# Hybrid decoder layer: order of the first loads and of one signal in the merge stage, place of one transpose job in the attention

**Profile.** One profiled execution on the slowest core, in us unless ns is written; L12 is line 12 of the kernel. 1 busy time (PEld: TensorE's weight loads), 2 busy tenths in 40 slices (PEclk: granted clock), 3 DMA queues, 4 the chain that ended last, 5 costly groups with the idle time before them and its releaser, 6 DMA issues. The chain is left out here.

```text
span 3991.7 us, 46238 instructions
## 1 busy us (share of the span) xinstructions
PE 3782.6 (95%) x16521; PEld 2293.6 (57%) x16523; DVE 1669.4 (42%) x4258; ACT 920.0 (23%) x1784; POOL 423.7 (11%) x594
## 2 busy tenths in 40 slices
PE   8999988999999996999999999499999999997999
PEld 4555555555555553444444444287888888886444
DVE  1111125566666564878778778500000000001444
ACT  1111123444444452011101111011111111111332
POOL 1111133121112210000000000000000000000121
PEclk9999997999999997999999999689999999998999
DMA  4111116000000004111111111459465477575332
GB/s 155 48 48 48 42 42 226 6 12 6 11 6 12 11 12 170 39 38 43 54 38 48 49 45 36 153 198 333 173 236 197 151 255 274 195 275 202 112 114 97
DMA packets 184554, 419.80 MB, mean 105 GB/s; under 512 B 12789, under 2 KB 49145, under 8 KB 184472
## 3 DMA queue, kind: packets, MB, share of 16 engines
q1 hardware_dynamic: 153592, 310.08, 22.2%
q10 hardware_dynamic: 18080, 62.40, 4.0%
q0 software_dynamic: 12800, 46.27, 3.3%
HBM read 330.71 MB, written 88.01 MB: 105 GB/s over the span
## 5 line engine op out<-in xcount | busy, mean ns | idle before, releaser
L1475 DVE SCALAR_TENSOR_TENSOR conv_acc<-conv_in,conv_tapsT,conv_acc 128x128 f32<-128x128 f32 x1920 | 511.9, 345 | 0.0
L464 PE MATMUL a_Z<-w_proj,a_hT 128*128 128x512 f32 (+1 forms) x1280 | 505.4, 556 | 0.7 <-ACT a_hT L341 0.7
L1380 PE MATMUL d_G<-w_merge,d_hT 128*128 128x512 f32 x1024 | 448.7, 596 | 0.0
L464 PEld LDWEIGHTS a_Z<-w_proj,a_hT 128*128 128x128 f32 x1280 | 242.5, 190 | 252.9 <-issue 237.9
L1802 PEld LDWEIGHTS e_GT<-e_xT,w_gate 128*128 128x128 f32 x3008 | 345.8, 193 | 23.3 <-issue 23.3
L1802 PE MATMUL e_GT<-e_xT,w_gate 128*128 128x128 f32 x3008 | 346.2, 276 | 0.9 <-DVE e_xT L1846 0.9
L1807 PE MATMUL e_UT<-e_xT,w_up 128*128 128x128 f32 x3008 | 343.6, 275 | 0.0
L1807 PEld LDWEIGHTS e_UT<-e_xT,w_up 128*128 128x128 f32 x3008 | 339.7, 192 | 0.0
L1817 PE MATMUL e_Y<-w_down,e_hT 128*128 128x512 f32 x752 | 335.3, 599 | 0.0
L1380 PEld LDWEIGHTS d_G<-w_merge,d_hT 128*128 128x128 f32 x1024 | 193.7, 192 | 232.6 <-issue 232.6
L1850 DVE TENSOR_TENSOR e_hT<-e_UT,e_siluT 128x512 f32<-128x512 f32 x47 | 32.5, 692 | 646.2 <-PE e_UT L1807 646.2
(11 more groups left out here) (346 smaller groups left out, 4409.6 us busy)
## 6 DMA issues: line engine op xcount, KB each, us to landing
w_gate<-in_w_exp_gate SPq DMA_DIRECT2D x32, 2048.0 KB, 11.4
w_up<-in_w_exp_up SPq DMA_DIRECT2D x32, 2048.0 KB, 16.3
w_down<-in_w_exp_down SPq DMA_DIRECT2D x32, 2048.0 KB, 22.0
y_d<-e_y_rows ACTq DMA_DIRECT2D x47, 512.0 KB, 9.0
y_d<-zero_row SPq DMA_DIRECT2D x4, 4096.0 KB, 29.3
w_proj<-in_w_in SPq DMA_DIRECT2D x4, 2048.0 KB, 15.4
a_x_rows<-in_x SPq DMA_DIRECT2D x16, 512.0 KB, 4.2
hT_d<-a_hT SPq DMA_DIRECT2D x16, 512.0 KB, 2.6
```

Source lines behind the costliest of these rows:

```text
L464: last = nc.tensor.matmul(Z[n][:, 0:m], hT[:, k, :], w[:, k, o:o + m], start=(k == 0), stop=(k == KD - 1))
L1380: last = nc.tensor.matmul(G[b][:, :], hT[:, k, :], K.wm[half][:, k, ts(b, HALF)], start=(k == 0), stop=(k == KD - 1))
L1475: ins = nc.vector.scalar_tensor_tensor(acc[:, k, :], src, cwT[:, k, t:t + 1], acc[:, k, :], ALU.mult, ALU.add)
```

**Old kernel.**

| what | value |
|---|---|
| time, median of 3 runs | 3994.45 us (3988.68 to 3994.56) |
| the profiled execution, its own time and its span | 3993.34 us, 3991.7 us |
| TensorE busy, whole span | 3782.6 us (95%) |
| TensorE busy between 629 and 1544 us (attention) | 874.97 of 915 us, mean granted clock 0.99 |
| VectorE and ScalarE busy in the same stretch | 554.36 and 439.33 us |
| last job of TensorE in the attention ends | about 1544.7 us |
| TensorE busy between 1544 and 1572 us | 0.76 of 28 us, granted clock 0.50 |
| first loads of the merge issued by SyncE | hT 1548.40, oT 1548.78, small loads 1549.25 to 1553.45, second merge weights from 1553.49 us |
| first loads issued by ScalarE | x 1548.33, w_attn 1548.73, w_conv 1549.22, w_o 1549.77 us |
| DMA rate between 1554 and 1587 us | 378 to 414 GB/s |
| TensorE busy between 1630 and 1700 us (merge) | 68.71 of 70 us |

**Computes.**

```python
def layer(x, p, i):
    h = rmsnorm(x, attn_norm_g[i])
    z = h @ w_in[i]                      # q, six K/V groups, gates, GLU input, two merge gates
    attn = nsa(q, kc, vc, k_sel, v_sel, k_win, v_win, nsa_gates, slopes)
    y_a = attn @ w_attn_out[i]
    y_c = silu(layernorm(causal_conv31(glu(z_conv)))) @ w_conv_out[i]
    mg = jax.nn.sigmoid(z[..., OFF_MERGE:] + merge_b[i])
    x = x + (mg[..., :D_MODEL] * y_a + mg[..., D_MODEL:] * y_c) @ w_out[i]
    x = x + hier_moe(rmsnorm(x, ffn_norm_g[i]), ...)   # 32 experts, two for each token
    gate = jax.nn.sigmoid(rmsnorm(x, ple_norm_g[i]) @ w_ple_gate[i] + b_ple_gate[i])
    return x + gate * (p[i] @ w_ple_proj[i])
```

**Patch.** In the attention, the transpose of the second group's window extras, `("Xm", t, 0, 1)`, leaves the end of the filler before tile t and becomes the first entry of the next filler, so that it comes behind the first score chunk of tile t. In the merge, VectorE raises `s_cv` before it waits for the small loads and not after. SyncE loads hT, then the seven small tensors, then oT, and waits for the small ones before it goes on to the second merge weights. ScalarE waits for hT and the small loads before it issues x, w_attn, w_conv and w_o.

```diff
--- before.py
+++ after.py
@@ -705,7 +705,7 @@
 
     def window(t):
         a, b = largest(t, 0, 0), largest(t, 0, 1)
-        return [("Xb", t)] + a + b[:1] + [("Xm", t, 0, 0)] + b[1:] + [("Xm", t, 0, 1)]
+        return [("Xb", t)] + a + b[:1] + [("Xm", t, 0, 0)] + b[1:]
     seq = first(0) + norms(0) + probs(0) + [("blocks", 0), ("taps", 0)] + window(0)
     for t in range(NT):
         more = t + 1 < NT
@@ -716,11 +716,11 @@
         a, b = largest(t, 1, 0), max_jobs(t, 1, 1)
         if more:
             q, c = first(t + 1)[:4], first(t + 1)[4:]
-            filler = a[:2] + q[:2] + a[2:4] + q[2:] + a[4:] + c[:1] + b[:1] + [("Xm", t, 1, 0)] + c[1:]
+            filler = [("Xm", t, 0, 1)] + a[:2] + q[:2] + a[2:4] + q[2:] + a[4:] + c[:1] + b[:1] + [("Xm", t, 1, 0)] + c[1:]
             filler += b[1:4] + norms(t + 1) + b[4:] + probs(t + 1) + [("fin", t, 1, 1), ("blocks", t + 1)]
             filler += [("Xm", t, 1, 1)] + window(t + 1)
         else:
-            filler = a + b[:2] + [("Xm", t, 1, 0)] + b[2:] + [("fin", t, 1, 1), ("Xm", t, 1, 1)]
+            filler = [("Xm", t, 0, 1)] + a + b[:2] + [("Xm", t, 1, 0)] + b[2:] + [("fin", t, 1, 1), ("Xm", t, 1, 1)]
         seq += spread(body, filler)
 
     out, pend, later = [], [], []
@@ -1282,13 +1282,14 @@
             sp.sem_inc(s_zl, 32)
             sp.dma_start(hT[:, :, :].rearrange("p k t -> p (k t)"),
                          K.hT_d[0].rearrange("p k t -> p (k t)")).then_inc(s_hl, 16)
-            sp.dma_start(oT[:, :, :].rearrange("p k t -> p (k t)"),
-                         K.oT_d[0].rearrange("p k t -> p (k t)")).then_inc(s_ol, 16)
             for t, v in ((mb[:, 0, :], K.merge_b[0, 0:D]), (mb[:, 1, :], K.merge_b[0, D:2 * D]),
                          (gain[:, :], K.ffn_norm_g[0]), (lng[:, :], K.conv_norm_g[0]),
                          (lnb[:, :], K.conv_norm_b[0]), (br[:, 0:NG], K.b_router_group[0]),
                          (br[:, NG:NL], K.b_router_expert[0])):
                 sp.dma_start(t, v.partition_broadcast(P)).then_inc(s_c, 16)
+            sp.dma_start(oT[:, :, :].rearrange("p k t -> p (k t)"),
+                         K.oT_d[0].rearrange("p k t -> p (k t)")).then_inc(s_ol, 16)
+            sp.wait_ge(s_c, 16 * 7)
 
             def step(j, now, lag1, lag2):
                 if not now:
@@ -1312,6 +1313,8 @@
 
         @block.scalar
         def _(act):
+            act.wait_ge(s_hl, 16)
+            act.wait_ge(s_c, 16 * 7)
             act.dma_start(xt[:, :], x_view[0]).then_inc(s_xl, 16)
             act.dma_start(wa[:, :, :], K.w_attn_out[0].rearrange("(k p) n -> p k n", p=P)).then_inc(s_wa, 16)
             act.dma_start(wc[:, :, :], K.w_conv_out[0].rearrange("(k p) n -> p k n", p=P)).then_inc(s_wc, 16)
@@ -1539,9 +1542,9 @@
                     wait_if(dve, s_th, 2 * (j - 1))
                     nc.vector.scalar_tensor_tensor(h2[:, :], x2[:, :], rstd[:, 0:1], gain[:, :],
                                                    ALU.mult, ALU.mult).then_inc(s_h2, 1)
+            dve.sem_inc(s_cv, 1)
             dve.sem_inc(s_re, 1)
             dve.wait_ge(s_c, 16 * 7)
-            dve.sem_inc(s_cv, 1)
             lagged(dve, c, step)
```

**Predicted.** The prediction took TensorE to bound both the attention and the merge's start. It summed 12 us (merge) and 6 us (attention) to 18 us off 3994.45, that is 3976.5 us, range 3966 to 3988.

**Outcome.** About level: a run takes 0.39% less time than it did.

The changed kernel took 3978.16 us (median, 3977.45 to 3981.54) against 3994.56 us, a ratio of 0.9961 with a 95% interval from 0.9952 to 0.9971: 16.4 us less. The profiled execution took 3978.76 us, its span is 3977.1 us instead of 3991.7 us.

The account below looks back on a forecast made before the run.

Parts of the forecast that it names:

- The attention's term: Attention: a score chunk of over 1 us covers waits of about 0.9 us; at most 11.1 us go, 6 us counted.
- The merge's term: Start of the merge: earlier signal to TensorE and small loads ahead of the large ones, counted as 12 us.
- the step that failed: Start of the merge: second merge weights start 3 us later, no longer behind the small loads, and land near 1579 us.
- early steps: Start of the merge: first gates about 20 us earlier, VectorE 15 us earlier, convolution output weights landing near 1578 us.
- first gates start: Start of the merge: TensorE computes the first gates as soon as hT lands, about 20 us earlier than 1572.8.
- VectorE starts: Start of the merge: small loads land near 1556 instead of 1571.8 us, so VectorE starts 15 us earlier.
- convolution output weights are there: Start of the merge: these weights start some 7 us later and land near 1578 us, where TensorE already waits.
- second transposes start: Merge: the second transposes, which follow VectorE's convolution, come near 1609 instead of 1621.2 us.
- The rival: Second merge weights land near 1590 us, attention only changes whom it waits for: about 5 us, 3989 us; no separate chance.

**Why the prediction was right in its sum and wrong in both of its terms.**

**Main cause.** The kernel became 16.4 us faster mainly because TensorE, which bounds the attention, no longer stands still while VectorE reduces the last maxima of a tile: its waits for the row of extras that comes of them fell from 11.1 to 1.6 us, and the attention shortened by 12.7 us. With that part of the change alone the kernel took 3981.83 instead of 3993.39 us, 11.6 us less (ratio 0.997, interval 0.9959 to 0.9981). With the merge part alone it took 3993.59 us (ratio 1.0, interval 0.9991 to 1.001). In the traces the start of the merge adds 3.0 us; in the time of the whole kernel that can't be told from none.

**The attention's term: right in mechanism, too small.** The prediction said that a score chunk of over 1 us would cover a wait of about 0.9 us, that 11.1 us could go at most, and that part of it would come back as other waits; it counted 6 us. The attention shortened by 12.7 us (941.99 to 929.31), more than the prediction held possible. Other traces bear this out: 927.31 us with the attention's part alone, 941.54 us with the merge part alone. One boundary between tiles, before the change (timeline, TensorE and VectorE):

```profile
1141.66 0.69 DVE L1193 TENSOR_REDUCE b_max_win<-b_X 128x4 f32<-128x512 f32 x1 [1.62 <-PE b_X L942]
1142.38 0.16 DVE L1202 TENSOR_REDUCE b_q_extra<-b_max_win 128x4 f32<-128x8 f32 x1
...
1142.69 0.60 PE L960 MATMUL b_X<-ident,b_q_extra 128*3 128x128 f32 x4 [1.07 <-DVE b_q_extra L1202]
```

and after it:

```profile
1142.23 1.88 PE L1011 MATMUL b_O<-b_pT_ring,vsel 128*65 128x512 f32 x4
1142.43 0.69 DVE L1193 TENSOR_REDUCE b_max_win<-b_X 128x4 f32<-128x512 f32 x1 [1.62 <-PE b_X L942]
1143.15 0.16 DVE L1202 TENSOR_REDUCE b_q_extra<-b_max_win 128x4 f32<-128x8 f32 x1
...
1143.55 0.79 PE L994 MATMUL b_X<-b_q_high_twice,b_keyA_win 128*128 128x512 f32 x1
...
1144.64 0.60 PE L960 MATMUL b_X<-ident,b_q_extra 128*3 128x128 f32 x4
```

The transpose has passed not only the chunk but also the last value matmuls of the tile before (L1011, four matmuls that end 1.88 us after the first starts). They need nothing of the reduction, and by the time that the transpose comes its row has been ready for over a microsecond. TensorE's idle time in the attention fell from 48.7 to 38.9 us (941.99 - 893.30, 929.31 - 890.41), so nothing of the 9.5 us taken off the waits for that row came back. Its busy time fell by another 2.9 us (893.30 to 890.41) for the same 4138 matmuls. At least part of that is spread between executions: two kernels with the same attention as before had 893.30 and 891.65 us, and two with the changed one 890.41 and 888.39. The rest stays unexplained.

That nothing comes back hangs on what covers the wait. When, in place of the move, one row score job was drawn ahead of the transpose, the waits for the extras fell from 11.1 to 4.2 us, but score chunks then waited 6.7 us for VectorE (0.2 before), the attention shortened by only 2.6 us, and the kernel took 3992.74 instead of 3993.39 us (ratio 1.0, interval 0.999 to 1.0009). Unlike the chunk and the value matmuls, that job gives VectorE a result to read; whether this or the other order of the banks made the new waits stays open.

**The merge's term: too large by four times, and the step that failed.** The prediction counted 12 us for an early signal to TensorE and for small loads ahead of the large ones. The traces show 3.0 us. Its early steps held, as times after the last job of the attention:

| step | before | predicted | after |
|---|---|---|---|
| first gates start | 29.2 us | 9 | 8.2 us |
| VectorE starts | 29.5 us | 12 to 15 | 15.0 us |
| convolution output weights are there | 27.0 us, not waited for | 34 | 36.9 us |
| second merge weights are there | 49.0 us, not waited for | 35 | 47.6 us |
| second gates start | 52.5 us | not given | 47.6 us |
| second transposes start | 77.6 us | 65 | 74.6 us |

The step that failed is the landing of the second merge weights (two loads of 2 MB). The prediction had them land near 1579 us, since they would no longer run behind the small loads. But they were issued 5.1 us later than before after the attention's last job, and the later one was still 32.1 us under way instead of 38.6, so that it landed 47.6 us after that job instead of 49.0: 1.4 us earlier, and not the 13 to 14 that 1579 asks for. It landed 48.7 us after it in the run of the merge part alone and 48.3 with the new order of the loads alone.

The small loads cost these weights time in either order: before, on their way beside them; now, 5.1 us of waiting until they are in. The rest of the way was set by something else. ScalarE's queue was sending the attention's and the convolution's output weights and then those of the output projection (4 MB, first needed in the second tile) at the same time. In 8 us, 538 packets of ScalarE's queue and 533 of SyncE's moved 2.14 and 1.06 MB, 4 KB a packet in the first and 2 KB in the second, so the second merge weights had a third of the 401 GB/s. At that rate the two loads of 2048 KB (4.19 MB) need 31 us, an estimate from these rows that comes near the 32.1 measured. The Trainium skill, DMA: Bandwidth & Descriptors, section on queues, rings and completion order, says that each DMA engine takes its queues in turn, a packet at a time; the equal counts of packets agree with it. With the output projection's weights loaded behind the second merge weights on SyncE's queue, the latter landed 41.3 us after the attention, TensorE no longer waited for them, and the stage (last job of the attention to the second transposes) took 69.2 instead of 74.6 us. The whole kernel took 3970.84 us (ratio 0.9942 against the kernel before, interval 0.9925 to 0.9958).

**Why 27.2 us of waiting were worth 3.** Before, TensorE stood still for 27.2 us at the start of the merge until VectorE announced the first tile. Its second gates, which need the second merge weights, started 52.5 us after the attention, 3.5 us behind the landing of these weights. In all these traces the second transposes start 25 to 28 us behind the second gates, so whatever TensorE did earlier, the stage could gain no more than about 3.5 us until the weights themselves came earlier. With the early signal alone TensorE then waited 13.1 us for VectorE, which began behind the last small load, and its second gates started 0.6 us behind the landing. With the new order of the loads alone it waited 7.5 us for the second merge weights. The stage took 74.2 and 75.0 us, and with both parts 74.6 (76.9 with the attention left as before); unchanged it took 77.6, 79.3 and 78.2 us in three kernels (the one before, the one with the attention's part alone, and one that changed the attention in another way). So each part gives 2.5 or 3.4 us against the kernel before, and together they give no more than one of them.

Part of what was won went to a slower clock. The stage in the view by windows (length, TensorE's busy time, and as the third number from the end its mean granted clock), before and after:

```profile
1543.59:1621.17 77.58, 46.06 (x108) 20.91 (x108) 42.54 (x140) 5.10 (x6) 0.98 (x3) 0.78 0.60 222
1532.81:1607.43 74.62, 52.33 (x108) 22.48 (x109) 42.62 (x140) 5.10 (x6) 0.98 (x3) 0.82 0.64 231
```

TensorE's idle time fell by 9.2 us (31.5 to 22.3), but the same 108 matmuls took 6.3 us more. The second gates started 4.9 us earlier after the attention and then took 15.87 instead of 13.90 us.

**The rival.** The prediction named as the strongest way to no gain that the second merge weights would land with the last of the large loads, near 1590 us. That is nearly what happened (near 1592 to 1593 us in the traces whose attention was unchanged; in the changed kernel 1580.4 us, 3.5 us ahead of the last of the large loads). The trace before held it already: its two loads landed near 1587.2 and 1592.6 us. It was paired with an attention that gives little, and this half didn't happen. The total, 18 us predicted and 16.4 measured, came out by luck: an error of 9 us too many in one term met one of 7 us too few in the other.

**What to carry to other kernels.**

A wait at the start of a stage is worth only the distance to the next thing that the stage needs: list when each of its loads lands, each one by itself and not as the median of a pair, and see which comes last. Here that distance was 3.5 us behind a wait of 27.2. When two queues share the DMA engines, look at the size of their packets: here 2 KB beside 4 KB got a third of the rate, and the load that was needed late was better placed behind the urgent ones, on the queue of the urgent ones. A job that waits for another engine's short result should stand behind work that is ready and that needs nothing of that engine. Work whose own result that engine must read may hide the wait and bring others: here it took 6.9 us off the wait, and 2.6 us were left in the attention.

**What the runs showed of the hardware.**

The split of the DMA rate between two queues was by packets and not by bytes: 538 packets with 2.14 MB against 533 with 1.06 MB, at 401 GB/s in all. It was the same in another trace, with the output projection's weights behind (534 with 2.09 MB against 559 with 1.11 MB in 8 us, 401 GB/s in all).

A low granted clock can follow waits of 2 us or less. In the kernel after, the eight matmuls from 1561.56 us took 6.46 us, where the same eight took 3.60 us in the kernel before, and the view by windows gives the granted clock (the number before the DMA's share):

```profile
1541.00:1549.00 8.00, 7.99 (x12) 3.45 (x13) 1.11 (x4) 0.00 (x0) 0.08 (x1) 0.65 0.79 270
1549.00:1558.00 9.00, 8.79 (x21) 3.61 (x19) 8.93 (x30) 1.91 (x2) 0.79 (x2) 1.00 1.00 372
1561.00:1568.00 7.00, 6.44 (x8) 2.52 (x8) 5.34 (x21) 0.14 (x1) 0.00 (x0) 0.56 1.03 401
...
1580.00:1588.00 8.00, 7.58 (x14) 3.36 (x15) 7.02 (x27) 0.00 (x0) 0.00 (x0) 0.74 0.48 134
```

Of the two levels, 2.4 GHz is the 1.00 of the second row, and the third row, at 0.56, was for most of its time at 1.2 GHz: TensorE had stood for 1.1 and 2.0 us just before, with 0.66 us of work between. It does not follow every such pair: in the kernel with the output projection's weights behind TensorE stood for 2.0 and 1.6 us at the same place, and the same eight matmuls took 3.70 us at a granted clock of 1.00. What decides between the two stays open. The Trainium skill, TensorE: Matmul & The Clock Gate, says in its part on the clock gate that the throttled state is the default and activity releases it; the rise from 0.65 to 1.00 under the first gates agrees. The slow stretch of 6.46 us lay in time that the loads took anyway. Two others did not: the second gates of the changed kernel, which took 15.87 instead of 13.90 us behind a wait of 7.08 us (last row, 0.74), and the 6.72 us in the kernel with the output projection's weights behind, which held back the next gates.
